# A hybrid decoder layer on eight cores: output rows in five buffers instead of four, and another order of row-block scaling, stores and turns

## The diff under test

Output block j goes to buffer j mod 5 instead of j mod 4; the fifth buffer is the last quarter of the tile's slot, where turned blocks 6 and 7 lie otherwise, so the turns of the tile after next wait for its store. In the gate phase VectorE scales six row blocks of the next tile (before: four there and three between the output norms), and two in the GLU phase (before: one). ScalarE's squares and GpSimd's rstd follow. SyncE issues seven stores in a row, two turns, the last store, and four turns; before, turns stood between the stores. The diff, cut to the changed lines:

```diff
@@ -152,7 +152,8 @@
         SB = carve(1056, F32)
-        ons = [[Area(s[:, 1024 * k:1024 * k + 1024]) for k in range(3)] + [Area(SB.base[:, 0:1024])] for s in slots]
+        ons = [[Area(s[:, 1024 * k:1024 * k + 1024]) for k in range(3)] + [Area(SB.base[:, 0:1024]),
+                Area(s[:, 3072:4096])] for s in slots]
         SS = [Area(SA_t[:]), Area(SA_t[:]), SB]
@@ -326,8 +327,8 @@
         o_x = sig("out_added", range(8))
-        x_add = [sig(f"x_added{k}", [(n, j) for n in range(N - 1) for j in (k, k + 4)], 16) for k in range(4)]
-        out_st = [sig(f"out{k}_st", [(n, j) for n in tn for j in (k, k + 4)], 16) for k in range(4)]
+        x_add = [sig(f"x_added{k}", [(n, j) for n in range(N - 1) for j in range(8) if j % 5 == k], 16) for k in range(5)]
+        out_st = [sig(f"out{k}_st", [(n, j) for n in tn for j in range(8) if j % 5 == k], 16) for k in range(5)]
 
@@ -368,7 +369,7 @@
             def store(n, j):
-                k = j % 4
+                k = j % 5
                 if n + 1 < N:
@@ -381,7 +382,7 @@
                     e.wait_ge(pool_g.sem, pool_g.at(n * NT - 1, 2))
-                    e.wait_ge(out_st[3].sem, out_st[3].at(n * NT - 2, 7))
+                    e.wait_ge(out_st[3].sem, out_st[3].at(n * NT - 2, 3))
                     e.dma_start_transpose(out=mem_area(n).v([[256, 8], [1, 128]], off=128 * j),
@@ -390,9 +391,9 @@
                 elif n > 1 and j < 6:
-                    e.wait_ge(out_st[j // 2].sem, out_st[j // 2].at(n - 2, j // 2 + 4))
+                    e.wait_ge(out_st[j // 2].sem, out_st[j // 2].at(n - 2, j // 2 + 5))
                 elif n > 1:
-                    e.wait_ge(gmm.sem, gmm.at(n - 2, 7))
+                    e.wait_ge(out_st[4].sem, out_st[4].at(n - 2, 4))
                 e.dma_start_transpose(out=hTs[n % 2].v([[128, 8], [1, 128]], off=1024 * j),
@@ -452,38 +453,27 @@
                 F = of_tile(n + 1) if n + 1 < N else []
+                if n > 1:
+                    advance(of_tile(n)[6])
                 advance(of_tile(n)[7])
...
                     advance(f)
-                for f in F[:1]:
-                    advance(f)
-                store(n - 1, 0)
-                store(n - 1, 1)
-                for f in F[1:2]:
-                    advance(f)
-                store(n - 1, 2)
-                store(n - 1, 3)
-                for f in F[2:3]:
-                    load_next(f)
-                store(n - 1, 4)
-                store(n - 1, 5)
-                for f in F[2:3]:
-                    turn_x(f)
-                store(n - 1, 6)
-                for f in F[3:4]:
+                for j in range(7):
+                    store(n - 1, j)
+                for f in F[:2]:
                     advance(f)
                 store(n - 1, 7)
-                for f in F[4:7]:
+                for f in F[2:6]:
                     advance(f)
...
                 store(N - 1, j)
-            for j in range(4, 8):
-                e.wait_ge(out_st[j % 4].sem, out_st[j % 4].at(N - 1, j))
+            for j in range(3, 8):
+                e.wait_ge(out_st[j % 5].sem, out_st[j % 5].at(N - 1, j))
 
@@ -626,7 +616,7 @@
                 F = of_tile(n + 1) if n + 1 < N else []
-                here = ((0, 1), (2, 2), (3, 3), (5, 4), (6, 5)) if n == 0 else ((3, 5), (5, 6))
+                here = ((0, 1), (2, 2), (3, 3), (5, 4), (6, 5)) if n == 0 else ((3, 4), (6, 5))
                 if n == 0:
@@ -639,7 +629,7 @@
                         if n > 0 and F:
-                            square(F[4])
+                            square(F[3])
                         lag_copy(n, 1)
@@ -779,11 +769,11 @@
                 F = of_tile(n + 1) if n + 1 < N else []
-                now = of_tile(n)[6 if n == 1 else 7:]
+                now = of_tile(n)[6:]
                 for j in range(6):
                     glu_tanh(n - 1, j)
-                    if j % 2 == 0 and j // 2 < len(now):
-                        square(now[j // 2])
+                    if now and j in (0, 2, 4, 5):
+                        square(now.pop(0))
                 decay_rows(n, 0)
@@ -795,8 +785,6 @@
                     score_exp(n, u, 0)
-                    if F and u == 3:
-                        square(F[3])
                     out_square(n - 1, 2 * u)
@@ -961,19 +949,19 @@
                 o = 4 * (j % 2)
-                k = j % 4
-                if j >= 4:
-                    e.wait_ge(out_st[k].sem, out_st[k].at(n, j - 4))
-                elif j < 3:
+                k = j % 5
+                if j >= 5:
+                    e.wait_ge(out_st[k].sem, out_st[k].at(n, j - 5))
+                elif j != 3:
                     e.wait_ge(gmm.sem, gmm.at(n, 7))
                 elif n > 0:
-                    e.wait_ge(out_st[k].sem, out_st[k].at(n - 1, j + 4))
+                    e.wait_ge(out_st[k].sem, out_st[k].at(n - 1, 3))
                 e.wait_ge(o_r.sem, o_r.at(n, j))
...
             def last_add(j):
-                k = j % 4
+                k = j % 5
                 e.wait_ge(x_last[j].sem, 16)
@@ -1010,7 +998,7 @@
                     e.wait_ge(pool_g.sem, pool_g.at(n - 1, 2))
-                    e.wait_ge(out_st[3].sem, out_st[3].at(n - 1, 7))
+                    e.wait_ge(out_st[3].sem, out_st[3].at(n - 1, 3))
                     if tiles[n][1] == 0:
@@ -1203,12 +1191,14 @@
                 F = of_tile(n + 1) if n + 1 < N else []
-                spots = iter(F[3:7] if n else F[:6])
+                spots = iter(F[:6])
 
...
 
+                if n > 0:
+                    next_scale()
                 window_sum(n, 0)
@@ -1221,8 +1211,7 @@
                 pool_gate(n, 0)
-                if n == 0:
-                    next_scale()
+                next_scale()
                 window_sum(n, 1)
@@ -1239,20 +1228,18 @@
                 F = of_tile(n + 1) if n + 1 < N else []
-                now = of_tile(n)[6 if n == 1 else 7:]
+                now = of_tile(n)[6:]
                 for p, j in enumerate(order(n)):
...
                     u_copy(n, j)
-                    if p % 2 == 1 and p // 2 < len(now):
-                        h_scale(now[p // 2])
+                    if now and p in (1, 3, 5, 6):
+                        h_scale(now.pop(0))
                 window_sum(n - 1, 2)
...
                     V_copy(tiles[n][0])
-                for f in F[:1]:
-                    h_scale(f)
                 out_norm(n - 1, 0)
@@ -1353,19 +1336,17 @@
                 F = of_tile(n + 1) if n + 1 < N else []
-                now = of_tile(n)[6 if n == 1 else 7:]
+                now = of_tile(n)[6:]
                 for j in range(6):
                     ssm_gate(n - 1, j)
-                    if j % 2 == 0 and j // 2 < len(now):
-                        front_rstd(now[j // 2])
+                    if now and j in (0, 2, 4, 5):
+                        front_rstd(now.pop(0))
                 halo_move(n - 1)
...
                     residual(n - 1, j)
-                    if F and j == 5:
-                        front_rstd(F[3])
-                for f in F[4:7]:
+                for f in F[3:6]:
                     front_rstd(f)
```

## What the kernel has to compute

```python
def reference(x, mem, ...):
    h = rmsnorm(x, g_pre)
    proj = h @ w_in                                  # (B, L, 2048)
    val, gate = proj[..., :1024], proj[..., 1024:]
    u_pool, u_ssm, q = val[..., :384], val[..., 384:768], val[..., 768:]
    y_pool = pool_mixer(u_pool, w_pool, pool_scale)  # causal window means, windows 2 4 8 16
    y_ssm = s5_mixer(u_ssm, ...)                     # diagonal complex state space, gelu, GLU
    y_att = memory_attention(q, mem, g_mem, w_kv)    # 4 heads, 256 memory rows
    y = jnp.concatenate([y_pool, y_ssm, y_att], -1) * jax.nn.silu(gate)
    return x + rmsnorm(y @ w_out, g_post)
# x (32, 2048, 1024) f32, mem (32, 256, 1024) f32, D_MODEL 1024
```

## Baseline

| what | value |
| --- | --- |
| time, median of 3 | 965.08 us (964.5 to 967.62) |
| the profiled execution | 961.03 us; slowest core's span 959.5 us, cores 951.5 to 959.5 us |
| busy share of the span | PE 94%, DVE 70%, ACT 65%, POOL 19% |
| stretch 175 to 280 us | PE busy 105.00 of 105 us, granted clock 1.00, DMA share 0.67 |
| stretch 280 to 385 us | PE busy 105.00 us, DVE 77.52, ACT 70.06, clock 1.00 |
| stretch 385 to 490 us | PE busy 104.83 us, DVE 76.86, ACT 70.25, clock 1.00 |
| stretch 700 to 805 us | PE busy 105.00 us, DVE 75.99, ACT 69.94, clock 1.00 |
| last stretch, 910 to 959 us | PE busy 41.74 of 49 us, clock 0.96 |
| DMA turn of a row block into its slot, issue to landing | 3.4 us in the median |

### Profiler output for the unedited kernel

One profiled execution on the slowest core, in us unless ns is written; L12 is line 12 of the kernel. 1 busy time (PEld: TensorE's weight loads), 2 busy tenths in 40 slices (PEclk: granted clock), 3 DMA queues, 4 the chain that ended last, 5 costly groups with the idle time before them and its releaser, 6 DMA issues.

```text
span 959.5 us, 16671 instructions; the slowest of 8 cores (951.5 to 959.5 us)
## 1 busy us (share of the span) xinstructions
PE 904.2 (94%) x5520; PEld 447.2 (47%) x5520; DVE 674.6 (70%) x791; ACT 625.9 (65%) x911; POOL 182.8 (19%) x227
## 2 busy tenths in 40 slices
PE   1878959899999999999999999999999999999996
PEld 0566424444554445544555444544555444544542
DVE  4873639677777569667777569657878568667857
ACT  5666477557964688467863687367863787267754
POOL 1500601402122120312122110312031120301030
PEclk9997899999999999999999999999999999999999
DMA  8935704729865596529954596629855695229354
GB/s 240 252 72 162 119 9 99 166 61 200 216 149 124 117 243 157 119 49 214 230 136 99 131 257 138 124 54 231 202 129 100 146 253 139 45 39 221 92 176 176
DMA packets 124596, 141.24 MB, mean 147 GB/s; under 512 B 91808, under 2 KB 96608, under 8 KB 124512
## 3 DMA queue, kind: packets, MB, share of 16 engines
q1 hardware_dynamic: 113568, 107.01, 41.8%
q0 software_dynamic: 10800, 33.10, 20.3%
q10 hardware_dynamic: 144, 0.07, 0.0%
HBM read 88.57 MB, written 33.55 MB: 127 GB/s over the span
## 4 chain that ended last, share of the span: by engine, by line
PE 85%; DMA 6%; ACT 3%; DVE 2%; issue 2%; SPq 1%; POOL 1%; ACTq 0%; DVEq 0%; POOLq 0%
PE ps_all L1425 35%; PE ps_all L1612 22%; PE ps_all L1402 8%; PE ps_all L1418 7%; PE ps_all L1554 3%; DMA wkv<-w_kv 2%; PE ps_all L1532 2%; DMA csT<-x 2%; PE ps_all L1487 1%; PE ps_all L1512 1%; DMA out<-slot_a 1%; PE ps_all L1505 1%; PE ps_all L1671 1%; PE ps_all L1463 1%; PE ps_all L1714 1%
## 5 line engine op out<-in xcount | busy, mean ns | idle before, releaser
L1612 PE MATMUL ps_all<-late,Gt 128*128 128x512 bf16 x1024 | 231.5, 380 | 0.0
L1425 PE MATMUL ps_all<-slot_a,wi 128*128 128x512 bf16 x832 | 190.1, 385 | 1.6 <-ACT wi L693 1.3
L1425 PE MATMUL ps_all<-late,wi 128*128 128x512 bf16 x832 | 184.3, 379 | 0.2 <-DVE slot_a L972 0.2
L1612 PEld LDWEIGHTS ps_all<-late,Gt 128*128 128x128 bf16 x1024 | 95.6, 98 | 124.5 <-issue 17.1
L1425 PEld LDWEIGHTS ps_all<-slot_a,wi 128*128 128x128 bf16 x832 | 79.9, 99 | 97.5 <-issue 8.3
L1425 PEld LDWEIGHTS ps_all<-late,wi 128*128 128x128 bf16 x832 | 79.6, 98 | 94.3 <-issue 0.3
L1294 POOL TENSOR_TENSOR st_in<-st_in,small 128x1 f32<-128x1 f32 x72 | 53.1, 737 | 278.4 <-ACT junk L510 278.3
L564 ACT ACTIVATE junk<-ps_all 128x1024 bf16<-128x1024 f32 x64 | 65.5, 1024 | 56.4 <-PE ps_all L1612 54.7
L1301 POOL TENSOR_TENSOR Gt<-late,Gt 128x512 bf16<-128x512 f32 x48 | 57.1, 1190 | 120.5 <-DVE late L881 120.4
L972 DVE SCALAR_TENSOR_TENSOR late<-ps_all,st_out,gpost 128x1024 f32<-128x1024 f32 x40 | 51.2, 1281 | 39.8 <-ACT st_out L573 36.7
L510 ACT ACTIVATE junk<-xn 128x1025 bf16<-128x1025 f32 x67 | 70.8, 1056 | 12.8 <-DMA xn<-x 12.3
(11 more groups left out here) (150 smaller groups left out, 1288.0 us busy)
## 6 DMA issues: line engine op xcount, KB each, us to landing
xn<-x SPq DMA_DIRECT2D x59, 512.0 KB, 4.5
out<-late SPq DMA_DIRECT2D x40, 512.0 KB, 5.8
late<-x POOLq DMA_DIRECT2D x32, 512.0 KB, 7.6
slot_a<-x POOLq DMA_DIRECT2D x24, 512.0 KB, 7.0
out<-slot_a SPq DMA_DIRECT2D x24, 512.0 KB, 5.6
Gt<-w_in SPq DMA_DIRECT2D x9, 512.0 KB, 17.1
xn<-mem SPq DMA_DIRECT2D x8, 512.0 KB, 4.4
wi<-x SPq DMA_DIRECT2D x8, 512.0 KB, 9.5
```

What stands on the lines that cost most here:

```text
L1425: ins = e.matmul(bank.v([[1, 512]], off=512 * h), lhsT=wi.v([[1, 128]], off=dc * 2048 + col), rhs=hTs[n % 2].v([[1024, 4], [1, 128]], off= ...
L1612: ins = e.matmul(out_bank(n, j).v([[1, 512]], off=512 * h), lhsT=Gt.v([[1, 128]], off=c * 1024 + j * 128), rhs=wo.v([[1, 512]], off=c * 10 ...
```

## On the chip

New time over old: 1.0283, so slower.

The kernel after takes 992.86 us in the median of 6 runs (986.75 to 993.63); the kernel before, timed beside it, 963.51 us. The ratio is 1.0283, 95% interval 1.0261 to 1.0305: 2.8% slower, outside the forecast range of 962 to 975 us. In the profiled execution the slowest core is core 6 with a span of 991.6 us (before: core 1, 959.5 us), 32.1 us more.

The account below looks back on a forecast made before the run. The prediction took TensorE to set the time where the change acts, with at best 2.7 us to gain. Its terms came together to -0.5 +2.3 us, so 967 us, within 962 to 975 us.

Parts of the forecast that it names:

- The bound: From 175 to 805 us TensorE sets the time, almost without a gap at clock 1.00; at best 2.7 us gained.
- VectorE's waits for stores: Before the seventh output norm: the change removes VectorE's 3.51 us wait, which cost TensorE 0.2 us.
- The chain: Gate phase: next tile's load follows seven stores and a turn; 0.3 us mean per tile, +2 us over six tiles.
- the sum for this load: Norm ends 454.5, residual 7.4 us, store and turn about 2, load 4.5: lands 468.5, ScalarE reads at 468.40.
- The slack between ScalarE and TensorE: Gate phase: the SiLU behind the square ends at 472.6, TensorE wants it at 474.8: 2.1 us of slack.
- The second chain: Tile's last block is scaled about 5 us before its u matmuls; scale, issue and turn take about as long.

## Looking back

### Why the prediction was wrong

**The bound was right.** TensorE was full in the kernel before: busy 104.83 to 105.00 of every 105 us at a granted clock of 1.00, with 2.7 us of waits between 170 and 850 us. So there was little to gain, and any new wait of TensorE goes into the time in full. VectorE's waits for stores did go away and gave nothing that could be measured.

**The chain was named rightly and its size was far off.** The prediction named the chain: the load of a row block now issues behind seven stores and a turn, ScalarE squares that block in the middle of the gate phase, and a SiLU that TensorE needs comes behind. It gave this 0.3 us of TensorE idle per tile, 2 us in all. Measured were 21.3 us in six tiles, 3.5 us each. The step that failed is the sum for this load. From the end of the seventh output norm to the landing of the load it had 14.0 us: 7.4 for the residual, 2 for the issue of store and turn, 4.5 for the load. In the third of the six tiles, whose chain was followed, it was 17.6 us: 0.5 us until the residual issues, 7.9 for it, 3.0 for store and turn (SyncE took 2.37 us for the turn alone), 6.2 for the load; over the six tiles it was 16.6 to 19.5 us. The sum took medians of a whole tile, in which other loads land faster (4.8 us in the median of this tile in the kernel after). The kernel before already held a nearer row: its load at 444.80 us, issued between two stores, took 8.6 us. That this load is slow because residual, store and turn are in flight beside it is likely and not shown.

The start of that norm was also about 1 us too early in the sum. It had 453.2 us, when VectorE was free in the kernel before, but the rstd that the norm reads was ready only at 454.25 us (ScalarE's timeline of the kernel before):

```profile
454.05 0.20 ACT L573 ACTIVATE st_out<-st_out 128x1 f32<-128x1 f32 x1
```

So the load came late, and ScalarE waited 4.46 us for it in that tile. The slack between ScalarE and TensorE was put at 2.1 us and was 1.4 us there (4.46 us of ScalarE's wait became 3.04 us of TensorE's) and 1.7 us in the other five. The sum had nothing left over in front of ScalarE, so whatever was short beyond this slack was lost in each tile.

**One term was put at nothing: the clock.** The sum priced idle time of TensorE and not what follows it. After TensorE had stood idle for 3.04 us its granted clock was 0.57 in the next 4 us, mostly its lower level of 1.2 GHz. The 32 matmuls behind the wait took 8.75 to 9.79 us in five tiles of six, against 7.07 us at full clock: 11.0 us more. The Trainium skill, "TensorE: Matmul & The Clock Gate", section "What's actually happening", says that the throttled state is the default and that activity releases it; the trace agrees with that rule, since the clock was at 1.00 through a full tile and fell behind the idle time. 21.3 and 11.0 us make 32.3 us, and the slowest core's span grew by 32.1 us.

**The second chain that was feared is small.** The last row block of a tile is now scaled shortly before its matmuls want it, and on the slowest core TensorE waited for a turn once, 0.6 us, and on no core longer than 2.0 us; the prediction had said that scale, issue and turn would about fit.

**The main cause** is the place of one load in SyncE's in-order queue together with the place of its square ahead of a SiLU in ScalarE's. With the load alone moved ahead of the seventh store the kernel took 962.59 us, 1.0018 times the kernel before (1.0004 to 1.0031); exchanged with the turn alone, 972.32 us, 1.0117 times (1.0075 to 1.0158). With the load as late as ever and two squares moved behind later SiLUs it took 958.7 us, 0.9979 times (0.9957 to 1.0000). With the scaling put back among the outputs and the queue left as it was it stayed at 987.66 us, 1.0277 times (1.0247 to 1.0306). And the kernel before, four buffers and all, with one load moved behind the eighth store, and so behind a late turn too, took 1048.19 us, 1.0904 times (1.0872 to 1.0937). The Trainium skill, "Perfetto Trace Analysis", section "Tensor Engine Instruction (MATMUL, LD_WEIGHTS)", calls ScalarE's and VectorE's execution queues strict FIFO. This case's trace agrees: ScalarE was idle for 4.46 us, to 483.37 us, in front of a square, though the projection for the SiLU behind it was done at about 481.2 us (an estimate: half of the 32 matmuls that start at 477.64 us and take 7.08 us).

**What stays open.** Whether the fifth buffer is worth anything once the stall is gone: the interval 0.9957 to 1.0000 touches 1. How the 11.0 us of clock and the 21.3 us of idle would part if one could be had without the other was not tried; the split is by the lengths of the matmul rows. Nor is it shown why this load lands more slowly than others and why its turn holds SyncE longer.

### What to carry to other kernels

When stores are bunched in an in-order queue, look up which loads stood between them, and for each find the first instruction that reads it and what that engine does next: a load that merely fills a buffer early may be the head of the critical engine's next operand. If a chain of DMA steps fits with nothing to spare in medians, count it as late, take for each step the durations seen under the same traffic, and add what the clock costs after an idle TensorE. The cure can be on the reader's side: the squares put behind the SiLUs made the late load harmless.

### What the runs showed of the hardware

- The cost of an idle TensorE is more than its idle time. In the kernel after, idle times of 3.02 to 4.91 us were followed by 1.7 to 2.7 us of loss at the lower clock, and idle times of 12.2 to 12.7 us, in the kernel before with one load late, by no more: 2.1 to 2.7 us. Those of 0.15 to 2.31 us in the kernel with the load first, and the one of 2.06 us in the kernel after, left the 32 matmuls at 7.07 us. In the kernel with the scaling put back one of 2.18 us was followed by 8.75 us, so idle time alone does not tell the cases apart.
- The load of 512 KB that the change puts behind seven stores and a turn landed slower when it was issued sooner: in six tiles of each kernel's slowest core it took 8.3 to 10.4 us when issued ahead of the seventh store, 6.6 to 8.7 us between that store and the turn, 5.2 to 7.5 us behind both. Part of what a better place in the queue gives is lost again this way. That the transfers beside it are the reason is not shown.
- A DMA turn of one row block holds SyncE for 1.2 us in the median, and for 1.5 to 3.5 us right behind the seventh store in the kernel after, before the next entry can issue.
